# Activations held still and 512 output channels streamed in the mixer output and gate projections

## The diff under test

The output and gate stages are done by groups of 512 output channels. A group takes four slabs; slab i of it holds rows 512 i to 512 i + 511 of the weights for all 512 channels, so its load reads 2 KB pieces from four stored slabs where the load before read one stored slab with 8 KB a partition. The activations are the stationary operand and the weights move; four banks of PSUM hold the results of the four token tiles, tokens by channels, and VectorE (output) or ScalarE's sigmoid (gate) reads them there. The transposes of result blocks are gone. In the last slab of the output stage the products go tile by tile, and LN1's steps follow each tile. The transposes of the normalised tiles stand between the products of `p @ ple_w_in`, behind the numbers in `PLE_TURNS`. GpSimd's two bias additions of LN1 move to VectorE. The multiplication by the gate runs one group behind, within the choices of the heads.

```diff
+PLE_TURNS = (7, 11, 13, 14)
...
-POOL_TILES = ((), (1, 2), ())
+POOL_TILES = ((), (), ())
...
+    ps_u = ps[2:4]
+    out_banks = [ps[4:8], ps[0:4]]
+    gate_banks = [[ps[b] for b in (2, 3, 6, 7)], [ps[b] for b in (0, 1, 4, 5)]]
+    def turn_bank(t, g):
+        return ps[(4 * t + g) % 6]
...
-            for s in range(2):
-                load_slab(AT_OUT + s, s)
+            def load_wide(at, i):
+                sp.wait_ge(lo_made, 2 * (at + i) + 1)
+                sp.dma_start(raw[i % 2][:, :].rearrange("p (s n) -> p s n", s=4),
+                             weights[at + i // 4 * 4:at + i // 4 * 4 + 4, :, i % 4 * 512:(i % 4 + 1) * 512
+                                     ].rearrange("s p n -> p s n")).then_inc(raw_landed[i % 2], 16)
+            for i in range(2):
+                load_wide(AT_OUT, i)
             sp.wait_ge(merged, DC + 1)
             sp.dma_start(b_ln_in[:, :], row(1)).then_inc(ln_in_landed, 16)
-            with sp.Fori(AT_OUT // 2 + 1, AT_Q // 2 - 2) as j:
-                for s in range(2):
-                    load_slab(2 * j + s, s)
+            for i in range(2, N_OUT - 4):
+                load_wide(AT_OUT, i)
...
-            with sp.Fori(AT_Q // 2 - 2, AT_Q // 2 + 1) as j:
-                for s in range(2):
-                    load_slab(2 * j + s, s)
+            for i in range(N_OUT - 4, N_OUT):
+                load_wide(AT_OUT, i)
+            for i in range(2):
+                load_slab(AT_Q + i, i)
...
-            low_parts(2, AT_Q // 2)
-            biases(ln_b, 1)
-            low_parts(AT_Q // 2, (AT_U + U_PLAIN) // 2)
+            low_parts(2, (AT_U + U_PLAIN) // 2)
...
+            def turned_hi(t):
+                for g in range(4):
+                    act.wait_ge(turned, 4 * t + g + 1)
+                    act.activation(h1_hi[:, 4 * g:4 * g + 4, t * P:(t + 1) * P],
+                                   turn_bank(t, g)[:, :].rearrange("p (c t) -> p c t", c=4), copy).then_inc(turn_hi, 1)
...
-            projections(AT_OUT, BLK_OUT, 0, copy)
+            with act.Fori(0, N_OUT // 2) as j:
+                for s in range(2):
+                    next_hi(AT_OUT, j, s, blk_done, BLK_OUT + 2 * j + s)
             def embedding_out(q):
                 t, c = q // 4, q % 4
                 act.wait_ge(pw_done, q + 1)
-                act.activation(emb[:, t, c * 512:(c + 1) * 512], ps[2 + q % 2][:, :], copy).then_inc(pw_evac, 1)
-            for q in (0, 1):
+                act.activation(emb[:, t, c * 512:(c + 1) * 512], ps[6 + q % 2][:, :], copy).then_inc(pw_evac, 1)
+            def normalise_1(t):
+                std_of(1, t)
+                normalise(res, 1, t)
+            for t in range(TD):
+                normalise_1(t)
+            for q in range(2):
                 embedding_out(q)
-            all_stds(1)
-            for t in range(TT):
-                embedding_out(2 * t + 2)
-                normalise(res, 1, t)
-                embedding_out(2 * t + 3)
-            for q in range(10, 16):
+            normalise_1(TD)
+            for q in range(2, 16):
                 embedding_out(q)
-            turned_hi(h1_hi, 1)
+                if q in PLE_TURNS:
+                    turned_hi(PLE_TURNS.index(q))
...
-            projections(AT_GATE, BLK_GATE, N_OUT + N_Q, ACT.Sigmoid)
+            def gates_of(g):
+                act.wait_ge(blk_done, BLK_GATE + 4 * g + 4)
+                for t in range(TT):
+                    act.wait_ge(gate_used, 4 * g + t + 1)
+                    act.activation(gate_s[t][:, :], gate_banks[g % 2][t][:, :], ACT.Sigmoid).then_inc(gate_read, 1)
+            for o in range(N_GATE):
+                next_hi(AT_GATE, o // 2, o % 2, blk_done, BLK_GATE + o)
+                if o % 4 == 0 and o > 0:
+                    gates_of(o // 4 - 1)
+            gates_of(3)
...
+            def turn(t):
+                wait_tile(pe, 1, t)
+                for g in range(4):
+                    if 4 * t + g >= 6:
+                        pe.wait_ge(turn_lo, 4 * t + g - 5)
+                    for c in range(4):
+                        last = pe.transpose(turn_bank(t, g)[:, c * P:(c + 1) * P],
+                                            res[:, t, (4 * g + c) * P:(4 * g + c + 1) * P], ident[:, :])
+                    last.then_inc(turned, 1)
+            def turned_ready(c):
+                if c % 4 == 0:
+                    pe.wait_ge(turn_lo, 12 + c // 4 + 1)
...
+            def wide_group(at, g, banks, left_hi, left_lo, ready=None, by_tile=False):
+                for i in range(4):
+                    pe.wait_ge(lo_made, 2 * (at + 4 * g + i) + 5)
+                    hi, lo = (tile[i % 2][:, :].rearrange("p (s c n) -> p c s n", s=4, c=4) for tile in (whi, wlo))
+                    def chunk(t, c):
+                        k, rows = 4 * i + c, slice(t * P, (t + 1) * P)
+                        bank = banks[t][:, :].rearrange("p (s n) -> p s n", s=4)
+                        pe.matmul(bank, left_hi[:, k, rows], hi[:, c, :, :], start=k == 0, stop=False)
+                        pe.matmul(bank, left_lo[:, k, rows], hi[:, c, :, :], start=False, stop=False)
+                        return pe.matmul(bank, left_hi[:, k, rows], lo[:, c, :, :], start=False, stop=k == DC - 1)
+                    if by_tile and i == 3:
+                        for t in range(TT):
+                            for c in range(4):
+                                last = chunk(t, c)
+                            last.then_inc(tile_done if t < TD else blk_done, 1)
+                    else:
+                        for c in range(4):
+                            if ready is not None:
+                                ready(4 * i + c)
+                            for t in range(TT):
+                                last = chunk(t, c)
+                        last.then_inc(blk_done, 1)
...
-            def projections(at, blk0, o0, rhs_hi, rhs_lo, second, chunk_ready=None):
-                def first(o, s, ready=None):
-                    pe.wait_ge(evac, blk0 + o - BLK_GLU + 1)
-                    block_of(ps_p[s], s, at + o, rhs_hi, rhs_lo, ready)
-                def then(o, s):
-                    pe.wait_ge(evac, blk0 + o - BLK_GLU + 3)
-                    pe.wait_ge(mt_used, o0 + o + 1)
-                    second(o, s).then_inc(mt_turned, 1)
-                first(0, 0, chunk_ready)
-                with pe.Fori(0, DC // 2 - 1) as j:
-                    first(2 * j + 1, 1)
-                    then(2 * j, 0)
-                    first(2 * j + 2, 0)
-                    then(2 * j + 1, 1)
-                first(DC - 1, 1)
-                then(DC - 2, 0)
-                then(DC - 1, 1)
-            def turn_block(o, s):
-                for t in range(TT):
-                    last = pe.transpose(ps_t[s][:, t * P:(t + 1) * P], mt[s][:, t * P:(t + 1) * P], ident[:, :])
-                return last
-            def key_scores(o, s):
-                pe.wait_ge(keys_landed, 16)
-                for t in range(TT):
-                    last = pe.matmul(ps_t[s][:, t * P:(t + 1) * P], mt[s][:, t * P:(t + 1) * P],
-                                     keys[:, bass.ds(o, 1), :].rearrange("p a n -> p (a n)"), start=True, stop=True)
-                return last
-            projections(AT_OUT, BLK_OUT, 0, m_hi, m_lo, turn_block, merged_ready)
+            for g in range(4):
+                pe.wait_ge(out_added, 4 * g + 4)
+                if g == 1:
+                    pe.wait_ge(evac, EV_Q + 2)
+                wide_group(AT_OUT, g, out_banks[g % 2], m_hi, m_lo, merged_ready if g == 0 else None, g == 3)
+            pe.wait_ge(out_added, 8 + 12)
             pe.wait_ge(ple_landed, 32)
             for q in range(16):
                 t, c = q // 4, q % 4
                 if q >= 2:
                     pe.wait_ge(pw_evac, q - 1)
                 for k in range(2):
-                    last = pe.matmul(ps[2 + q % 2][:, :], p_sb[:, k, t * P:(t + 1) * P],
+                    last = pe.matmul(ps[6 + q % 2][:, :], p_sb[:, k, t * P:(t + 1) * P],
                                      pw_sb[:, k, c * 512:(c + 1) * 512], start=k == 0, stop=k == 1)
                 last.then_inc(pw_done, 1)
+                if q in PLE_TURNS:
+                    turn(PLE_TURNS.index(q))
+            def query(o, s, ready=None):
+                pe.wait_ge(evac, EV_Q + o + 1)
+                block_of(ps_p[s], s, AT_Q + o, h1_hi, h1_lo, ready)
+            def key_scores(o, s):
+                pe.wait_ge(keys_landed, 16)
+                pe.wait_ge(evac, EV_Q + o + 3)
+                pe.wait_ge(mt_used, o + 1)
+                for t in range(TT):
+                    last = pe.matmul(ps_t[s][:, t * P:(t + 1) * P], mt[s][:, t * P:(t + 1) * P],
+                                     keys[:, bass.ds(o, 1), :].rearrange("p a n -> p (a n)"), start=True, stop=True)
+                last.then_inc(mt_turned, 1)
+            query(0, 0, turned_ready)
+            with pe.Fori(0, DC // 2 - 1) as j:
```

(177 more changed lines are left out.)

2 lines of the change are left out of this document (removed).

## What the kernel has to compute

```python
mix = merged @ w_out                                   # (512, 2048) @ (2048, 2048): the output stage
h = layer_norm(alpha * h + mix, ln1_g, ln1_b)          # LN1
ple = rms_norm(p @ ple_w_in, ple_norm_g) * sigmoid(h @ ple_w_gate)   # p: (512, 256); the gate stage
q = (h @ w_q).reshape(b, s, 8, 2, 128)                 # the query stage
sc = einsum('bsrch,rckh->bsrck', q, sub_keys)          # then two top-16 choices, 128 picks a token
ffn = sum over the 128 picked experts of softmax gate * gelu(h . u[e]) * v[e]
h = layer_norm(alpha * h + ffn + ple, ln2_g, ln2_b)
```

## Where the time went without the edit

| what | before |
|---|---|
| median time | 4085.68 us |
| profiled execution: its time, its span | 4084.85 us, 4083.1 us |
| TensorE busy | 3998.3 us (98%) |
| VectorE / ScalarE / GpSimd busy | 2728.9 / 1381.3 / 1932.6 us |
| transposes of result blocks (L1470), busy | 19.2 us, x128 |
| products of `p @ ple_w_in` (L1488), busy | 28.2 us, 64 records |
| DMA | 859.10 MB, mean 210 GB/s |

### Its profile

How to read it: one execution, slowest core, us unless ns; L and a number is a source line. 1 busy time by engine, 2 the same in 40 slices (tenths; PEclk the granted TensorE clock), 3 DMA queues, 4 the chain that set the end, 5 groups by cost and what they waited for, 6 DMA issues and landing times.

```text
span 4083.1 us, 61598 instructions
## 1 busy us (share of the span) xinstructions
PE 3998.3 (98%) x22081; PEld 3469.9 (85%) x22081; DVE 2728.9 (67%) x3608; ACT 1381.3 (34%) x1665; POOL 1932.6 (47%) x1036
## 2 busy tenths in 40 slices
PE   6999999999999999999999999999999999999997
PEld 5888888878886888889999999999878888888886
DVE  7555555556614566786777777777348777878778
ACT  3333333342223223334444444444222323332322
POOL 7344443334543444457777777772033433343331
PEclk9999999999999999999999999999999999999998
DMA  6444444433431236677888888863657787787875
GB/s 216 152 152 151 151 151 151 152 129 141 168 148 72 93 113 246 237 242 236 233 231 231 231 233 236 236 175 118 234 217 305 293 322 298 299 319 297 319 288 196
DMA packets 330925, 859.10 MB, mean 210 GB/s; under 512 B 98489, under 2 KB 180425, under 8 KB 260585
## 3 DMA queue, kind: packets, MB, share of 16 engines
q1 hardware_dynamic: 151368, 559.52, 38.2%
q10 hardware_dynamic: 101664, 164.19, 11.6%
q0 software_dynamic: 77824, 134.52, 11.2%
HBM read 771.35 MB, written 222.03 MB: 243 GB/s over the span
## 4 chain that ended last, share of the span: by engine, by line
PE 81%; issue 10%; POOL 5%; DVE 2%; DVEq 1%; DMA 1%; ACT 1%; ACTq 0%; POOLq 0%; SPq 0%
PE bank L1569 8%; PE bank L1570 8%; PE bank L1571 8%; PE bank L1510 8%; PE bank L1512 8%; PE bank L1511 8%; PE bank L1253 8%; PE bank L1255 8%; PE bank L1254 8%; POOL wlo L691 4%; PE bank L1433 2%; PE bank L1434 2%; PE bank L1435 2%; DVE res L1584 0%; PE bank L1407 0%
## 5 line engine op out<-in xcount | busy, mean ns | idle before, releaser
L691 POOL TENSOR_TENSOR wlo<-raw,whi 128x1024 fp32r<-128x1024 f32 x296 | 762.7, 2597 | 980.6 <-ACT whi L869 462.8
L761 POOL DMA_INDIRECT gates_d<-sel_g,place_u x384 | 730.4, 1902 | 208.0 <-DMA gates_d<-sel_g,place_u 117.9
L1253 PE MATMUL bank<-h_hi,whi 128*128 128x512 f32 x1968 | 775.8, 394 | 3.8 <-DVE h_lo L1584 2.4
L1255 PE MATMUL bank<-h_hi,wlo 128*128 128x512 f32 x1968 | 767.4, 390 | 0.0
L1254 PE MATMUL bank<-h_lo,whi 128*128 128x512 f32 x1968 | 766.7, 390 | 0.0
L1569 PE MATMUL bank<-whi,ew_hi 128*128 128x512 f32 x1536 | 598.5, 390 | 9.1 <-DVE wlo L1584 9.1
L1570 PE MATMUL bank<-wlo,ew_hi 128*128 128x512 f32 x1536 | 598.2, 389 | 0.0
L1571 PE MATMUL bank<-whi,ew_lo 128*128 128x512 f32 x1536 | 598.0, 389 | 0.0
L776 POOL DMA_INDIRECT row<-v_rows_d,expert_u x128 | 214.0, 1672 | 631.1 <-DVE res L2178 529.8
L1510 PE MATMUL bank<-h_hi,p_hi 128*128 128x256 f32 x1600 | 453.0, 283 | 3.1 <-DVE p_lo L1584 1.7
L1511 PE MATMUL bank<-h_lo,p_hi 128*128 128x256 f32 x1600 | 452.8, 283 | 0.0
(11 more groups left out here) (316 smaller groups left out, 7192.2 us busy)
## 6 DMA issues: line engine op xcount, KB each, us to landing
raw<-in_weights SPq DMA_DIRECT2D x338, 1024.0 KB
v_rows_d<-in_weights ACTq DMA_DIRECT2D x96, 1024.0 KB
x_raw<-in_weights SPq DMA_DIRECT2D x50, 1024.0 KB, 5.2
v_rows_d<-in_weights SPq DMA_DIRECT2D x32, 1024.0 KB
gates_d<-zeros SPq DMA_DIRECT2D x32, 768.0 KB, 9.8
act_d<-mt ACTq DMA_DIRECT2D x128, 192.0 KB
act_in<-act_d SPq DMA_DIRECT2D x32, 768.0 KB, 7.8
gate_in<-gates_d SPq DMA_DIRECT2D x32, 768.0 KB, 10.2
```

Of the source, the lines that this page charges most:

```text
L691: pool.tensor_tensor(wlo[slot][:, part], raw[slot][:, part], whi[slot][:, part].bitcast(F32), ALU.subtract).then_inc(lo_made, 1)
L761: pool.indirect_dma_start(out=places_d, out_offset=bass.IndirectOffsetOnAxis(ap=place_u[:, t, k:k + 1], axis=0), in_=sel_g[:, t, k:k + 1], ...
L1253: pe.matmul(bank[:, :], whi[slot][:, cols], rhs_hi[:, c, :], start=c == 0, stop=False)
L1255: last = pe.matmul(bank[:, :], wlo[slot][:, cols], rhs_hi[:, c, :], start=False, stop=c == DC - 1)
```

## On the chip

The edit hardly moved the run time (-0.23%).

The changed kernel takes 4075.79 us (median of 15 runs, 4074.44 to 4079.9), the kernel before 4085.68 us (15 runs, 4083.81 to 4088.91). The ratio is 0.9977, with a 95% interval of 0.997 to 0.9984: faster by 9.9 us where 19 us were forecast, and 1.8 us above the upper end of the range.

The account below looks back on a forecast made before the run. TensorE was taken to bound the kernel where the change acts. Gains of 15.2 us from transposes, 2.7 us in the passage and 1 us at the first query products summed to 19 us: 4067 us, range 4061 to 4074.

Parts of the forecast that it names:

- The direction: Whole kernel: faster by over 0.2%, chance 0.88; within 0.2%, 0.08; slower by over 0.2%, 0.04.
- the output stage's term: Output stage: fourteen sets of four transposes leave TensorE's queue at 0.49 us each, 6.9 us, all on the path.
- a stretch in the middle of the stage: Output stage: TensorE never idles over 80 us, at full clock, so only shortening its own queue counts.
- The strongest counter-case: Wide slabs: 2 KB loads land late, 1.5 us of TensorE waiting at each of 32, 4115 us; slower, chance 0.04.
- The gate stage: Gate stage: sixteen sets of transposes gone, 7.8 us, with about 0.5 us of waiting for ScalarE at its end.
- The passage to the queries: Last output product to first query product: 41.0 us becomes 28 + 7.3 + 3 = 38.3 us, a gain of 2.7 us.
- The early wait for ScalarE: Embedding products: about 3 us, as ScalarE must normalise three tiles before it empties the first embedding bank.
- The first query products: Start of the query products: slow ones behind a wait of 2.4 us, some 1 us gained.

## Looking back

### Why the prediction was wrong

The direction and most terms held. The size did not: 19 us were forecast, 9.9 us measured.

- **Main cause: a wait that the new order of the output stage brought.** The step that failed is the output stage's term: the forecast took all that its transposes had cost as gained, 6.9 us inside the stage and the two sets at its end beside it, and put new waiting there at nothing. That is 8.2 us to the first embedding product (182.29 us less the 174.1 us that 768 products take at full rate). Measured: 0.80 us. The weights come in slabs of 1 MB, and at the output stage's third slab TensorE waited 5.33 us for the low part that GpSimd makes, and the nine products behind ran at a granted clock of 0.50 (1.2 GHz), another 1.9 us (3.95 against 2.04). The wide order needs a slab's whole low part, the old one half of it. With the low parts made in halves by chunks of rows, so that TensorE could begin a slab on its first half, the kernel took 4070.73 us and the wait was 1.00 us; with only the third slab's load issued earlier it took 4067.67 us, and the stage 174.09 us, with no wait. The same early load in the kernel before changed nothing measurable: 4084.11 us against 4085.84, ratio 0.9998 (0.9989 to 1.0008). The forecast rested on a stretch in the middle of the stage (busy 80.00 of 80.00 us) and not on its start, where a slab lands late. TensorE did not idle there before the change either, but narrowly: the half that it needed was ready 0.9 us ahead (1108.1 against 1109.0 us).
- **The wait needs two conditions, and a third lengthens it.** The two are the whole-slab demand, and the load issued behind a wait and behind a 1 MB load, landing at 1104.6 us in both kernels: without the first the wait was 1.00 us, without the second none. The third is VectorE's four additions of a bias row to the residual, beside which GpSimd's two halves took 8.32 instead of 4.76 us. With the additions held back the wait was 1.79 us, the stage 177.77 us and the kernel 4070.33 us. By the Trainium skill, "GPSIMD Engine Reference", 1. Specifications, GpSimd's path to SBUF is shared with VectorE, with contention when VectorE's instruction has two SBUF inputs. The trace agrees: the additions read two SBUF tiles, and the lengthening goes when they are held back (4.8 us for the two halves, with the slab landing as late), and it moves from the third slab to the fourth (7.44 us) when the third is made early.
- **The strongest counter-case looked at the slabs too, but at the wrong mechanism.** It had loads in 2 KB pieces landing late at all 32 wide slabs, for 4115 us. They did not: the third slab's rounding began at 1104.62 against 1104.57 us before. TensorE waited for one slab of 32, and for its low part, not for its load alone.
- **The gate stage: right.** Forecast 7.8 us for the transposes and 0.5 us at its end; measured 8.09 us (182.31 to 174.22). Four transposes cost 0.49 us of queue, and their distance, not their listed 0.60 us, was the right price. The products with weights moving ran at the old rate.
- **The passage to the queries: right in kind, 0.9 us too good.** From the first instruction behind the last large product of the output stage to the first query product it took 41.0 us before. The forecast, with the transposes of the normalised tiles laid between the embedding products, was 38.3 us; it measured 39.21 us. The early wait for ScalarE was 3.38 us where 3 were forecast, but the clock behind it fell too (0.58 over 3.7 us), and six pieces of the embedding products (a piece fills one bank) took 11.9 us; at the 1.72 us that a piece takes later in the passage they would take 10.3. The forecast had nothing for that 1.6 us. Part of it did not show, as the forecast priced the products and transposes at their listed 28 and 7.3 us, where by distances between starts they take some 27.5 and 7.0. With ScalarE emptying the first four banks before it normalised the last tiles, the passage took 34.90 us at a clock of 1.00, and the kernel 4072.23 us.
- **The first query products: right.** They ran slowly before the change, behind a wait of 2.42 us, at a granted clock of 0.54 over 3.7 us. About 1 us was forecast from their running at full rate, the clock there is now 1.00, and the stretch to the gate stage is 1.25 us shorter.

In the forecast's own sum, then, the failing term is the 6.9 us of the output stage with its tail, and what it missed is 7.4 us of new waiting and slow clock. Most of the rest, 0.9 us, is the passage, where the lower clock was priced at nothing. On the clock, the Trainium skill, "TensorE: Matmul & The Clock Gate", section "What's actually happening", names two states, 1.2 and 2.4 GHz. The rows agree: 0.50 behind the 5.33 us wait, 1.00 on either side.

### What to carry to other kernels

Price an operation in a full queue by the distance between its neighbours' starts, and check each new order against the stage's first slabs, not against its steady middle. When the loop order changes, ask for every wait what share of a buffer the first instruction now needs: a late transfer that was hidden for half a buffer can be bare for a whole one. A wait of TensorE has to be priced with the slow products that can follow it.

### What the runs showed of the hardware that was not expected

- A wait of 1.79 us cost about 1.9 us more in slow products (granted clock 0.58 over 4.0 us), as much as a wait of 5.33 us; after 1.00 us the granted clock stayed at 1.00.
- GpSimd's subtraction of a 128 x 1024 half takes 2.38 us alone and 3.98 to 4.38 us for the third slab's halves beside VectorE's additions of two SBUF tiles; the additions are slowed as well (up to 4.29 us against 2.29 us for one of 128 x 2048). Which of two is slowed went by which began first: before the change the half began at 1105.71 us and took 2.39, and the addition that began at 1105.72 took 4.53; after it the addition that began at 1105.21 took 2.29, and the half that began at 1105.76 took 3.98.
- Moving operands that step over 512 elements between blocks of 128 ran at the rate of contiguous ones, three in 0.68 us, and the third slab, loaded in 2 KB pieces, landed as early (1104.6 us) as with 8 KB a partition.
